# The next tile's input transpose, its norm and the pooling sums move into the down-projection of the second FFN

### What is the reference?

```python
def reference(x, ...):
    h = x
    for i in range(DEPTH):                      # DEPTH = 2
        hn = rms_norm(h, norm_mix[i])
        if i % 2 == 0:
            mix = pool_mixer(hn, pool_w[j], pool_b[j], pool_scale[j])
        else:
            mix = swa_sink_attention(hn, attn_w_qkv[j], ...)
        h = h + mix
        hn = rms_norm(h, norm_ffn[i])
        h = h + conv_glu_ffn(hn, ffn_w_in[i], ffn_conv_w[i], ffn_conv_b[i], ffn_w_out[i])
    return rms_norm(h, norm_f)

def pool_mixer(h, w, b, scale):                 # windows 2, 4, 8, 16 on four groups of 256 features
    # p = mean of the last `win` tokens of a group, less the token itself
    y = einsum('bsgc,gcd->bsgd', p, w) + b
    return y * scale
```

### Which lines change?

The input transpose with its norm becomes a function, `head_s1`, and the pooling sums of two chunks another, `head_pool_pair`. For tile 0 they run at the start as before. For every later tile, `head_s1` is recorded in FFN 1 of the tile before, behind the last convolution chunk and ahead of the first down-projection matmul; the four calls of `head_pool_pair` follow the first four down-projection chunks, one behind each. The transposed input no longer goes to `h` but to `hx`, eight chunks that lie in the memory of the attention buffers `qT` and `oT`; the add behind the pooling matmul reads `hx` and writes `h`. The body of `head_pool_pair` is that of the loop it replaces, apart from its source.

```diff
-        qT = sb("qT", [128, 8, 512], BF16)
+        qo = sb("qo", [128, 8192], BF16)
+        hxv = qo[:, :].bitcast(F32)
+
+        class _V:
+            def __init__(self, base):
+                self.base = base
+
+            def __getitem__(self, key):
+                p, c, cols = key
+                lo = 0 if cols.start is None else cols.start
+                hi = 512 if cols.stop is None else cols.stop
+                return qo[p, self.base + c * 512 + lo: self.base + c * 512 + hi]
+        qT = _V(0)
+        oT = _V(4096)
+
+        def hx(c):
+            return hxv[:, c * 512:(c + 1) * 512]
+
+        def hx_alias(c):
+            return [("q", 2 * c), ("q", 2 * c + 1)] if c < 4 else [("o", 2 * (c - 4)), ("o", 2 * (c - 4) + 1)]
...
-        oT = sb("oT", [128, 8, 512], BF16)
...
-            def feed(self, c):
+            def feed(self, c, src=None, key=None):
                 k = st["sq"] % 3
                 st["sq"] += 1
-                E(ACT, lambda: nc.scalar.activation(out=sqb[k][:, :], in_=h[:, c, :], func=AF.Square),
-                  r=[("h", c)], w=[("sq", k)])
+                src = h[:, c, :] if src is None else src
+                key = ("h", c) if key is None else key
+                E(ACT, lambda: nc.scalar.activation(out=sqb[k][:, :], in_=src, func=AF.Square),
+                  r=[key], w=[("sq", k)])
                 self.pend.append(k)
...
-        def ffn(l, t, nm_next):
+        def ffn(l, t, nm_next, mid=None):
...
             finish_chunk(*pend_fin[0])
+            cbs = mid() if mid is not None else []
             for d in range(8):
...
                     nm_next.mm(keep=1)
+                if d < len(cbs):
+                    cbs[d]()
+            for cb in cbs[8:]:
+                cb()
...
-        for t in range(NT):
+        def head_s1(t):
...
+                wk = [("hx", c)] + hx_alias(c)
                 if c % 2 == 0:
-                    E(ACT, lambda: nc.scalar.copy(h[:, c, :], ps[b][:, :]), r=[("ps", b)], w=[("h", c)])
+                    E(ACT, lambda: nc.scalar.copy(hx(c), ps[b][:, :]), r=[("ps", b)], w=wk)
                 else:
-                    E(DVE, lambda: nc.vector.tensor_copy(h[:, c, :], ps[b][:, :]), r=[("ps", b)], w=[("h", c)])
-                nm.feed(c)
+                    E(DVE, lambda: nc.vector.tensor_copy(hx(c), ps[b][:, :]), r=[("ps", b)], w=wk)
+                nm.feed(c, hx(c), ("hx", c))
...
+            return nm.finish()
+
+        def head_pool_pair(t, ri, pair):
+            g = pair[0] // 2
+            L = g + 1
+            w = 2 ** L
+            hp = {}
+            cur = {}
...
+        PAIRS = [(7, 6), (5, 4), (3, 2), (1, 0)]
+
+        def make_mid(tn):
+            def mid():
+                ri_ = head_s1(tn)
+                return [(lambda pr=pr: head_pool_pair(tn, ri_, pr)) for pr in PAIRS]
+            return mid
+
+        assert stop_after == "final"
+        ri0 = head_s1(0)
+        for pr in PAIRS:
+            head_pool_pair(0, ri0, pr)
+        for t in range(NT):
+            nm2 = Norm()
...
-                E(DVE, lambda: nc.vector.tensor_tensor(out=h[:, c, :], in0=SCR[tm][:, 0:512], in1=h[:, c, :], op=ALU.add),
-                  r=[("scr", tm), ("h", c)], w=[("h", c)])
+                E(DVE, lambda: nc.vector.tensor_tensor(out=h[:, c, :], in0=SCR[tm][:, 0:512], in1=hx(c), op=ALU.add),
+                  r=[("scr", tm), ("hx", c)], w=[("h", c)])
...
-                      r=[("ps", b)] + PARK, w=[("q", c)])
+                      r=[("ps", b)] + PARK, w=[("q", c), ("hx", c // 2)])
...
-                  r=[("ps", bo), ("scr", rc)], w=[("o", c)])
+                  r=[("ps", bo), ("scr", rc)], w=[("o", c), ("hx", 4 + c // 2)])
...
-            ffn(1, t, nm5)
+            ffn(1, t, nm5, mid=(make_mid(t + 1) if t + 1 < NT else None))
```

More of the change, by code:

```diff
@@ L292, in finish, with scale_norm @@
                 return ri
-        def scale_norm(eng, out_ap, wkeys, c, gi, ri):
+        def scale_norm(eng, out_ap, wkeys, c, gi, ri, src=None, skey=None):
+            src = h[:, c, :] if src is None else src
+            skey = ("h", c) if skey is None else skey
             if eng is DVE:
-                E(DVE, lambda: nc.vector.scalar_tensor_tensor(out=out_ap, in0=h[:, c, :], scalar=pc(P_G + gi * 8 + c),
+                E(DVE, lambda: nc.vector.scalar_tensor_tensor(out=out_ap, in0=src, scalar=pc(P_G + gi * 8 + c),
                                                               in1=SCR[ri][:, 0:512], op0=ALU.mult, op1=ALU.mult),
-                  r=[("h", c), ("scr", ri)] + PARK + wkeys, w=wkeys)
+                  r=[skey, ("scr", ri)] + PARK + wkeys, w=wkeys)
             else:
@@ L434, in build @@
                     load_x(4 * (t + 1) + tb)
[L435 to L449, removed]
-                for c in pair:
[L451 to L455, removed]
-                for c in pair:
[L457 to L469, removed]
@@ new lines, in head_s1 @@
+            return nm.finish()
[5 more added lines that the diff above has]
+            cur = {}
+            for pi_, c in enumerate(pair):
+                hp[c] = NSCR + 2 + pi_
+                E(DVE, lambda: nc.vector.tensor_copy(SCR[hp[c]][:, 0:16], halo[:, c, :]), r=[("halo", c)], w=[("scr", hp[c])])
+            for c in pair:
+                scale_norm(DVE, SCR[hp[c]][:, 16:528], [("scr", hp[c])], c, 0, ri, hx(c), ("hx", c))
+            if t < NT - 1:
+                for c in pair:
+                    E(DVE, lambda: nc.vector.tensor_copy(halo[:, c, :], SCR[hp[c]][:, 512:528]),
+                      r=[("scr", hp[c])], w=[("halo", c)])
+            for c in pair:
+                cur[c] = hp[c]
+            s0 = 0
+            for lv in range(L):
+                sh = 2 ** lv
+                s1 = s0 + sh
+                for c in pair:
+                    nx = scr()
+                    cc_ = cur[c]
+                    E(DVE, lambda: nc.vector.tensor_tensor(out=SCR[nx][:, s1:528], in0=SCR[cc_][:, s1:528],
+                                                           in1=SCR[cc_][:, s1 - sh:528 - sh], op=ALU.add),
+                      r=[("scr", cc_)], w=[("scr", nx)])
+                    cur[c] = nx
+                s0 = s1
+            for c in pair:
+                cc_ = cur[c]
+                E(DVE, lambda: nc.vector.scalar_tensor_tensor(out=hn[:, c, :], in0=SCR[cc_][:, 16:528], scalar=1.0 / w,
+                                                              in1=SCR[hp[c]][:, 16:528], op0=ALU.mult, op1=ALU.subtract),
+                  r=[("scr", cc_), ("scr", hp[c])], w=[("hn", c)])
+            if t == 0:
@@ L470, in build @@
                 for c in pair:
                     cc_ = cur[c]
[L472 to L484, removed]
+                    tm = scr()
@@ new lines, in head_pool_pair @@
+                    E(DVE, lambda: nc.vector.tensor_tensor(out=SCR[tm][:, 0:16], in0=SCR[cc_][:, 16:32],
+                                                           in1=par[:, P_IC + g * 16:P_IC + g * 16 + 16], op=ALU.mult),
+                      r=[("scr", cc_)] + PARK, w=[("scr", tm)])
+                    E(DVE, lambda: nc.vector.tensor_tensor(out=hn[:, c, 0:16], in0=SCR[tm][:, 0:16], in1=SCR[hp[c]][:, 16:32],
+                                                           op=ALU.subtract),
+                      r=[("scr", tm), ("scr", hp[c]), ("hn", c)], w=[("hn", c)])
```

### What did one profiled run look like?

One profiled execution on the slowest core, in us unless ns is written; L12 is line 12 of the kernel. 1 busy time (PEld: TensorE's weight loads), 2 busy tenths in 40 slices (PEclk: granted clock), 3 DMA queues, 4 the chain that ended last, 5 costly groups with the idle time before them and its releaser, 6 DMA issues.

```text
span 3734.9 us, 49294 instructions; the slowest of 8 cores (3731.4 to 3734.9 us)
## 1 busy us (share of the span) xinstructions
PE 2755.6 (74%) x13584; PEld 1283.0 (34%) x13584; DVE 2088.0 (56%) x2734; ACT 1714.4 (46%) x2842; POOL 1384.0 (37%) x1838
## 2 busy tenths in 40 slices
PE   0141488859795888949896788949897688959897
PEld 0010144424432334424443334424443234423443
DVE  0330427566484737567484746658374754849374
ACT  0130336445572736446462636527463545627363
POOL 2020214326280625507261533708262342806142
PEclk9765799979997899969998799969998799979998
DMA  9999932324233232313233232323333131323322
GB/s 119 125 130 128 150 124 91 130 72 133 78 111 121 95 120 80 130 71 124 89 125 129 81 111 80 130 79 119 108 110 138 67 121 70 127 82 111 116 100 87
DMA packets 63917, 402.63 MB, mean 108 GB/s; under 512 B 7072, under 2 KB 7200, under 8 KB 33184
## 3 DMA queue, kind: packets, MB, share of 16 engines
q1 hardware_dynamic: 60336, 357.52, 28.8%
q0 software_dynamic: 3312, 41.94, 10.0%
HBM read 424.61 MB, written 57.67 MB: 129 GB/s over the span
## 4 chain that ended last, share of the span: by engine, by line
PE 46%; DVE 14%; issue 13%; ACT 10%; another core or an unknown queue 8%; POOL 7%; DMA 1%; DVEq 0%; ACTq 0%; POOLq 0%; SPq 0%
PE ps L373 17%; PE ps L384 15%; POOL actb L361 7%; DVE scr L348 4%; PE ps L526 4%; DVE PT L596 3%; PE ps L647 3%; ACT scr L338 2%; PE ps L622 2%; ACT ub L336 2%; PE ps L277 1%; PE ps L537 1%; ACT scr L493 1%; DVE h L496 1%
## 5 line engine op out<-in xcount | busy, mean ns | idle before, releaser
L373 PE MATMUL ps<-hn,wslot 128*128 128x512 bf16 x5632 | 1302.3, 392 | 223.9 <-DMA wslot<-wbf 174.1
L348 DVE SCALAR_TENSOR_TENSOR scr<-ub,par_s,scr 128x512 f32<-128x512 f32 x1408 | 1247.9, 953 | 325.8 <-ACT scr L338 289.5
L373 PEld LDWEIGHTS ps<-hn,wslot 128*128 128x128 bf16 x5632 | 560.1, 100 | 964.8 <-issue 342.9
L342 POOL COPY carry<-ub 128x2 f32<-128x2 f32 x616 | 315.6, 540 | 1302.8 <-ACT ub L336 1302.4
L384 PE MATMUL ps<-actb,wslot 128*128 128x512 bf16 x2816 | 668.1, 393 | 115.5 <-POOL actb L361 109.0
L338 ACT ACTIVATE scr<-ps,par_s 128x512 f32<-128x512 f32 x704 | 554.6, 788 | 165.2 <-POOL actb L361 165.2
L361 POOL TENSOR_TENSOR actb<-scr 128x512 bf16<-128x512 f32 x352 | 545.3, 1550 | 74.9 <-ACT scr L359 57.4
L336 ACT COPY ub<-ps 128x512 f32<-128x512 f32 x704 | 408.4, 580 | 347.6 <-PE ps L373 347.1
L269 ACT ACTIVATE sq<-h 128x512 bf16<-128x512 f32 x320 | 199.9, 629 | 718.1 <-DVE h L388 560.4
L384 PEld LDWEIGHTS ps<-actb,wslot 128*128 128x128 bf16 x2816 | 282.4, 100 | 483.0 <-issue 173.0
L317 POOL COPY ub<-carry 128x2 f32<-128x2 f32 x616 | 360.9, 612 | 216.1 <-DVE scr L348 210.8
(11 more groups left out here) (63 smaller groups left out, 1822.4 us busy)
## 6 DMA issues: line engine op xcount, KB each, us to landing
wslot<-wbf SPq DMA_DIRECT2D x216, 1024.0 KB, 5.5
wslot<-wbf SPq DMA_DIRECT2D x128, 704.0 KB, 4.0
wbf<-wall POOLq DMA_DIRECT2D x16, 2048.0 KB, 229.6
xin<-x SPq DMA_DIRECT2D x32, 512.0 KB, 6.9
out<-xout SPq DMA_DIRECT2D x32, 512.0 KB, 2.7
wbf<-wall POOLq DMA_DIRECT2D x3, 1536.0 KB, 256.7
wslot<-wbf SPq DMA_DIRECT2D x8, 512.0 KB, 3.6
wbf<-wall POOLq DMA_DIRECT2D x2, 1024.0 KB, 257.2
```

Source lines behind the costliest of these rows:

```text
L342: E(POOL, lambda: nc.gpsimd.tensor_copy(carry[:, ci, :], UB[u][:, 512:514]), r=[("ub", u, "m")], w=[("cy", ci)])
L348: E(DVE, lambda: nc.vector.scalar_tensor_tensor(out=SCR[cc][:, 0:512], in0=UB[u][:, tap:tap + 512], scalar=pc(wc), in1=SCR[cc][:, 0:512], ...
L373: E(PE, lambda: nc.tensor.matmul(ps[b][:, :], wslot[s][:, kc * 512 + sub * 128: kc * 512 + sub * 128 + 128], hn[:, kc, :], start=(kc == 0) ...
```

### What were the times without the change?

| | |
|---|---|
| time, median of 3 runs | 3736.54 us (lowest 3736.39) |
| time of the profiled execution | 3735.95 us |
| its span, slowest core | 3734.9 us (cores: 3731.4 to 3734.9) |
| TensorE (PE) busy | 2755.6 us, 74% |
| VectorE (DVE) busy | 2088.0 us, 56% |
| ScalarE (ACT) busy | 1714.4 us, 46% |
| GpSimd (POOL) busy | 1384.0 us, 37% |

### What did the forecast say?

Engines working mostly one after another at tile boundaries were taken as the cost: 88.5 us before, 68.6 us after (8.3 + 39.7 + 5 + 9.2 + 6.4), about 139 us saved over seven; forecast 3600 us, range 3565 to 3645 us.

### What happened to the run time?

Faster: a run takes 4.1% less time than it did.

| | before | after |
|---|---|---|
| time, lowest run | 3736.39 us | 3581.99 us |
| time, median | 3848.59 us of 10 runs | 3584.86 us of 9 runs |
| time of the profiled execution | 3735.95 us | 3583.42 us |
| its span, slowest core | 3734.9 us | 3582.4 us |
| PE / DVE / ACT / POOL busy | 74 / 56 / 46 / 37% | 77 / 58 / 48 / 39% |

The ratio of after to before is 0.9593, interval 0.9579 to 0.9606: the kernel became faster by 4.1%, some 152 us. In most of the ten runs of before, and in some runs of the other kernels, one half of the chip ran at a lower granted clock; the ratios and the ranges of times leave those out, and the other runs of before lie at 3736.4 to 3736.9 us.

A forecast was written before the change was run, and what follows sets the result against it.

The forecast's parts named there:

- the one forecast: At each of seven tile boundaries, pooling sums (23.6 us, VectorE alone) and input transpose with norm (9.7 us) leave the stretch.
- the first term of the forecast's difference: Boundary before the change, from the last convolution activation's end at 3252.7 us to the pooling matmul: 88.5 us.
- transposes, squares and norm sum ahead of the first down-projection matmul: Head at the boundary after the change: about 8.3 us, being 9.7 us less its last two activations.
- eight down-projection chunks with stalls: FFN 1 down-projection after the change: eight chunks at 29.8/6, 39.7 us, plus about 5 us of stalls, an estimate.
- final norm, without ScalarE's load of a function table (1.28 us): Final norm at the boundary after the change: 9.2 us, since the table load now falls in the head.
- output: Output transpose at the boundary after the change: 6.4 us.
- the transpose and norm would win little: Head moved before the down-projection: its 9.7 us do not become free; about 8.3 us now precede the chunks.
- The stalls: Down-projection: about 5 us, as adds into h queue behind pooling pairs and the clock may dip at the start.
- The feared case: Stalls keep TensorE's clock at 0.53 for all eight chunks: some 38 us more per boundary, about 3860 us; slower: chance 0.03.

### What the prediction had right, and the step that failed

The main cause of the outcome is the one forecast: the pooling sums, 23.6 us in which VectorE worked alone and TensorE idled at every tile boundary, now run beside the down-projection. With the input transpose and its norm moved but the sums left behind the output, the kernel ran at 0.9994 of the time before (0.9979 to 1.0008), and TensorE waited 24.9 us for the sums again; with the sums moved as well it ran at 0.9593. The sums need the moved transpose and norm ahead of them, so the two parts only work together.

The step that failed is the length of a boundary in the kernel before, the first term of the forecast's difference. It was put at 88.5 us, from the end of the last activation of FFN 1's convolution to the pooling matmul at the last boundary, and seven times that was taken for the whole. Over all seven boundaries, to the activation behind that matmul, it measures 91.3 us. So a boundary saves 22.2 us, not 19.9, and the whole came out at 152 us, not 139.

- Of the 2.8 us that were missing, 1.1 are the end of the count. Counted to the activation behind the pooling matmul, where the kernel after has no gap since the matmul runs beneath the last output copies, the last boundary is 89.6 us.
- The other 1.7 us are the choice of the boundary: the last is the shortest of seven, whose mean is 91.3. In the longest (93.4 us) the last output copy waited 2.49 us for a store to finish, against 1.19 us in the last; what sets these waits was not tested. The two copies in the kernel before, with the wait in brackets:

```profile
1175.61 0.58 ACT L407 COPY xout<-ps 128x512 f32<-128x512 f32 x1 [2.49 <-DMA out<-xout]
...
3307.42 0.58 ACT L407 COPY xout<-ps 128x512 f32<-128x512 f32 x1 [1.19 <-DMA out<-xout]
```

- The kernel after gives back 0.5 us of this: its boundaries have a mean of 69.1 us, against 68.6 forecast. Over seven boundaries the saving is 155.6 us; some 3 us come back elsewhere in the tiles.

The terms of the boundary after the change held, as measured at its last boundary:

| step of the prediction | forecast, us | measured, us |
|---|---|---|
| transposes, squares and norm sum ahead of the first down-projection matmul | 8.3 | 9.06 |
| eight down-projection chunks with stalls | 39.7 + 5 | 43.75 |
| final norm, without ScalarE's load of a function table (1.28 us) | 9.2 | 9.29 |
| output | 6.4 | 6.38 |
| sum | 68.6 | 68.5 |

That the sum agrees to 0.1 us is in part luck: the first line came out 0.8 us longer and the second 0.95 us shorter than forecast.

- That the transpose and norm would win little was right: they leave 9.7 us behind the output, and in exchange the first down-projection matmul starts 9.06 us after the last convolution activation, when by about that time two chunks had been done before.
- The stalls were right in kind and nearly in size. Two waits and one chunk at a lower clock came to 4.0 us at that boundary. With the sums cut into eight pieces, one behind each chunk, the boundaries are 4.8 us shorter and the kernel runs at 0.9502. The stall is the queue: an add of 0.69 us that TensorE needs soon stood behind the pooling sums of two chunks, which took 6.5 to 7.8 us.
- The feared case, a clock of 0.53 through all eight chunks, did not come. The granted clock over the down-projection was 0.96, one chunk alone was slow, and 1.00 without stalls. The price put on it, 38 us a boundary, was also somewhat high: 39.7 us of chunks at 0.53 would take 35 us longer.

The measured median of 3584.86 us, and likewise 0.9593 of the 3736.54 us from which the forecast started, 3584 us, lie in the range of 3565 to 3645 us, in the lower half of it.

### What carries over to other kernels?

When one engine works alone at a stage boundary, look for a stage in which that engine is nearly free (here VectorE, 4 us busy in 30 us of down-projection) and record the work there, with a buffer that breaks the dependency; count what must go in front of that stage as a cost, for here it ate all that it saved. Where an engine works through its instructions in program order, the grain of the moved work matters: a piece between two urgent instructions should be about as short as the time between them (5 us here). Pieces of 6.5 and 7.8 us held TensorE up, pieces of up to 5.2 us did not, and cutting four pieces into eight was worth another 34 us. Read a stage that repeats from all its repetitions, not from one.

### What was not expected of the hardware?

TensorE's granted clock fell behind a short wait, but not every time. These are windows of the kernel after at its last boundary: a chunk, the wait of 2 us, the chunk behind it, and the next (columns: stretch, its length, busy us of PE, PEld, DVE, ACT, POOL, granted clock, DMA share, GB/s).

```profile
3145.80:3150.70 4.90, 4.90 (x23) 2.04 (x21) 4.90 (x9) 0.00 (x0) 0.00 (x0) 1.00 0.47 147
3150.70:3152.70 2.00, 0.02 (x1) 0.05 (x1) 1.96 (x6) 0.63 (x1) 0.00 (x0) 1.00 0.47 59
3152.70:3159.50 6.80, 6.80 (x24) 2.71 (x25) 6.76 (x14) 0.63 (x1) 0.00 (x0) 0.75 0.22 90
3159.50:3164.40 4.90, 4.90 (x25) 2.25 (x23) 2.84 (x5) 0.63 (x1) 0.00 (x0) 1.00 0.64 217
```

The clock was still 1.00 during the wait and averaged 0.75 over the chunk behind it: part of that chunk ran at 1.2 GHz, the rest at 2.4 GHz, and it took 1.7 us more than the others. The same happens at five of the seven boundaries of this core. At the first and the fourth the clock stays at 1.00 behind a wait of 2.25 us, as TensorE's timeline at the fourth shows (L407 is a down-projection chunk, L297 a matmul of the norm's sum, the wait before it stands in brackets):

```profile
1932.57 0.38 PE L297 MATMUL ps<-sq,ones_bf 128*128 128x512 bf16 x1 [0.63 <-ACT sq L289]
1932.79 4.91 PE L407 MATMUL ps<-actb,wslot 128*128 128x512 bf16 x22
1939.95 0.38 PE L297 MATMUL ps<-sq,ones_bf 128*128 128x512 bf16 x1 [2.25 <-ACT sq L289]
1940.18 4.91 PE L407 MATMUL ps<-actb,wslot 128*128 128x512 bf16 x22
1946.21 0.38 PE L297 MATMUL ps<-sq,ones_bf 128*128 128x512 bf16 x1 [1.12 <-ACT sq L289]
```

Here the chunk behind the wait takes its usual 4.91 us, and TensorE then waits another 1.12 us, for the add that stands behind the next piece of sums. So most of the 1.7 us of a slow chunk is time that TensorE would have waited anyway: the three waits here sum to 4.0 us, and the two waits and the 1.7 us of the slow chunk at the other boundaries to 4.0 us at the last and some 4.6 us at the rest. The down-projection takes 43.9 and 44.0 us at the two boundaries without a fall, 43.8 to 44.4 us at the five with one. In the profile of the kernel with eight pieces, which has no such waits, the clock fell within none of the seven down-projections. Why the same wait is followed by a fall at some boundaries only was not tested.

The Trainium skill (TensorE: Matmul & The Clock Gate, "Part 1: The HAM clock gate") says that a hardware monitor sets the clock by how busy TensorE has been recently, with a half and a full rate; the fall after the wait and the return to 1.00 in the next window agree with it, and the two boundaries without a fall are left open by it.
